# Stage borders of a two-layer decoder trunk: parts of the half product, semaphore clears, and the order of ScalarE's jobs

## The edit

It does six things. (1) The semaphore clears at each block's end go to SyncE, ScalarE and VectorE instead of four engines, the longest run of numbers first. (2) In both mixers' ends the half product of the feed-forward's first weight, once in one piece ahead of the last turn, is cut: five of its eight parts, a wait for the last sum, one part, the last turn, one part, a wait for VectorE's `x_lo`, one part. At the end of the first feed-forward the half product of the GLA mixer is cut likewise, and the sixth turn comes before the gate logits. (3) In a feed-forward the second weight's load goes ahead of the taps, its low part is made half by GpSimd and half by VectorE, and VectorE does so ahead of its first token difference. (4) In the down projection the x norms of tiles 2 and 3 and the high parts of tiles 1 to 3 (with VectorE's and TensorE's counterparts) move to later steps. (5) Behind the down projection ScalarE's x norms of tiles 6 and 7 come before the high parts of tiles 5 and 6, and VectorE's orders change with them. (6) In the last DeltaNet head ScalarE splits the output weight of index 4 after it scales the values.

```diff
@@ -59,7 +59,7 @@
         return made[-1]
 
     def clear():
-        engines = (nc.sync, nc.gpsimd, nc.scalar, nc.vector)
+        engines = (nc.sync, nc.scalar, nc.vector)
         numbers = sorted(s.num for s in made)
         first = 0
         runs = []
@@ -67,7 +67,7 @@
             if n == len(numbers) or numbers[n] != numbers[n - 1] + 1:
                 runs.append(range(numbers[first], numbers[n - 1] + 1))
                 first = n
-        for n, run in enumerate(runs):
+        for n, run in enumerate(sorted(runs, key=len, reverse=True)):
             engines[n % len(engines)].sem_clear(run)
         nc.all_engine_barrier()
 
@@ -112,9 +112,10 @@
         pool.tensor_tensor(self.w_lo[:, :], self.raw[:, :], self.w_hi[:, :].bitcast(F32), ALU.subtract) \
             .then_inc(self.s_lo, 1)
 
-    def half_product(self, pe):
-        pe.wait_ge(self.s_lo, 1)
-        for kt in range(KT):
+    def half_product(self, pe, tiles):
+        for kt in tiles:
+            if kt == 0:
+                pe.wait_ge(self.s_lo, 1)
             f = slice(kt * P, (kt + 1) * P)
             product3(pe, self.banks[:, 0:HALF], self.w_hi[:, f], self.w_lo[:, f], self.x_hi[:, kt, 0:HALF],
                      self.x_lo[:, kt, 0:HALF], kt == 0, kt == KT - 1)
@@ -239,6 +240,7 @@
     s_raw = [ahead.s_raw] + [sem(f"w_raw{i}") for i in range(1, FFN_RAWS)]
     s_step = [sem(f"step_operands_arrived{i}") for i in range(FFN_RAWS + 1)]
     s_hi, s_lo = ahead.s_hi, ahead.s_lo
+    s_value_low = sem("first_value_low")
     s_sum = sem("weight_sums")
     s_prod = sem("product_done")
     s_b12 = sem("far_tokens_used")
@@ -371,6 +373,8 @@
                 return
             if n >= FFN_RAWS:
                 sp.wait_ge(s_lo, raw_released(n - FFN_RAWS))
+            if n == FFN_RAWS + 1:
+                sp.wait_ge(s_value_low, 1)
             sp.dma_start(raw[n % FFN_RAWS][:, :], w_up[layer, n // 2 + n % 2 * FT]).then_inc(s_raw[n % FFN_RAWS], 16)
 
         def store_hidden(p):
@@ -416,8 +420,9 @@
             sp.wait_ge(s_xn, t + 1)
             sp.dma_start(x_out[t], xn[t % 2][:, :]).then_inc(s_xout[t % 2], 16)
 
+        load(1)
         sp.dma_start(taps[:, :, :], conv_w[layer]).then_inc(s_taps, 16)
-        for n in range(1, 6):
+        for n in range(2, 6):
             load(n)
         for p in range(FT):
             if p == FT - 1:
@@ -514,7 +519,10 @@
             combine(3, values[:, far], sums[:, 1, :], ALU.subtract, made + 2)
             lows((pair, A12))
 
-        for n in range(1, 2 * PLAIN):
+        pool.wait_ge(s_hi, 2)
+        pool.tensor_tensor(part_of(w_lo, 1)[:, near], raw[1][:, near], part_of(w_hi, 1)[:, near].bitcast(F32),
+                           ALU.subtract).then_inc(s_lo, 1)
+        for n in range(2, 2 * PLAIN):
             low(n, raw[n % FFN_RAWS][:, :])
         for s in s_rstore:
             pool.wait_ge(s, 16)
@@ -784,10 +792,10 @@
             near_m = {SEVENTH + 1: 0, SEVENTH + 2: 1, SEVENTH + 5: 2, SEVENTH + 7: 3}.get(d)
             if near_m is not None:
                 near_deviation(near_m)
-            near_x = {SEVENTH + 4: 0, SEVENTH + 6: 1, SEVENTH + 9: 2, FOURTH + 1: 3}.get(d)
+            near_x = {SEVENTH + 4: 0, SEVENTH + 6: 1, FOURTH: 2, FOURTH + 2: 3}.get(d)
             if near_x is not None:
                 x_deviation(near_x)
-            near_high = {SEVENTH + 8: 0, FOURTH + 2: 1, FOURTH + 3: 2, FOURTH + 4: 3}.get(d)
+            near_high = {SEVENTH + 8: 0, FOURTH + 1: 1, FOURTH + 4: 2, FOURTH + 5: 3}.get(d)
             if near_high is not None:
                 x_high(near_high)
         for j in range(NT // 2):
@@ -803,10 +811,10 @@
         x_high(4)
         x_deviation(5)
         far_deviation(7)
+        x_deviation(6)
         x_high(5)
-        x_deviation(6)
+        x_deviation(7)
         x_high(6)
-        x_deviation(7)
         x_high(7)
 
     @block.vector
@@ -988,6 +996,9 @@
                 dve.tensor_tensor(x_lo[:, ks, at], turned[TURNED_IN[t]][:, ks, :], plain32(x_hi[:, ks, at]),
                                   ALU.subtract).then_inc(s_free, 1)
 
+        dve.wait_ge(s_hi, 2)
+        dve.tensor_tensor(part_of(w_lo, 1)[:, far], raw[1][:, far], plain32(part_of(w_hi, 1)[:, far]), ALU.subtract) \
+            .then_inc(s_value_low, 1)
         dve.wait_ge(s_taps, 16)
         first_difference(0)
         for p in range(PLAIN):
@@ -1048,12 +1059,12 @@
                 elif after == 5:
                     near_right(n)
             near_m = {SEVENTH + 3: 0, SEVENTH + 5: 1, SEVENTH + 8: 2, FOURTH: 3}.get(d)
-            near_x = {SEVENTH + 5: 0, SEVENTH + 7: 1, SEVENTH + 10: 2, FOURTH + 2: 3}.get(d)
+            near_x = {SEVENTH + 5: 0, SEVENTH + 7: 1, FOURTH + 1: 2, FOURTH + 3: 3}.get(d)
             if near_x is not None:
                 x_normed(near_x)
             if near_m is not None:
                 m_normed(near_m)
-            near_low = {SEVENTH + 9: 0, FOURTH + 3: 1, FOURTH + 4: 2, FOURTH + 5: 3}.get(d)
+            near_low = {SEVENTH + 9: 0, FOURTH + 2: 1, FOURTH + 5: 2, FOURTH + 6: 3}.get(d)
             if near_low is not None:
                 x_low(near_low)
         for j in range(NT // 2):
@@ -1068,11 +1079,11 @@
         x_normed(5)
         m_normed(6)
         left_gain(7)
+        m_normed(7)
+        x_normed(6)
         x_low(5)
-        x_normed(6)
-        m_normed(7)
+        x_normed(7)
         x_low(6)
-        x_normed(7)
         x_low(7)
 
     @block.tensor
@@ -1087,6 +1098,8 @@
 
         def ready(n):
             pe.wait_ge(s_lo, n + 1)
+            if n == 1:
+                pe.wait_ge(s_value_low, 1)
             if n >= 2:
                 pe.wait_ge(s_conv, n - 1)
 
@@ -1220,7 +1233,7 @@
                 if d in (4 * HALVED - 1, 6 * HALVED - 1) and j < NT // 2 - 1:
                     last.then_inc(s_bank, 1)
             last.then_inc(s_prod, 1)
-            t = {SEVENTH + 7: 0, FOURTH: 1, FOURTH + 1: 2, FOURTH + 3: 3}.get(d)
+            t = {SEVENTH + 7: 0, FOURTH: 1, FOURTH + 3: 2, FOURTH + 4: 3}.get(d)
             if t is not None:
                 turn(t)
         held(0)
@@ -1228,16 +1241,19 @@
         held(2)
         turn(4)
         held(3)
+        turn(5)
         if lead is not None:
             pe.wait_ge(s_free, 4)
             lead.near_logits(pe, range(KT))
-        turn(5)
-        if lead is not None:
-            lead.half_product(pe, range(0, KT // 2))
+            lead.half_product(pe, range(0, 2))
         turn(6)
         if lead is not None:
-            lead.half_product(pe, range(KT // 2, KT))
+            lead.half_product(pe, range(2, 5))
         turn(7)
+        if lead is not None:
+            lead.half_product(pe, range(5, 6))
+            pe.wait_ge(s_free, NT)
+            lead.half_product(pe, range(6, KT))
 
 
 def constants(nc, ctx):
@@ -1708,8 +1724,13 @@
                 turn(n)
             pe.wait_ge(s_post, place(NT - 2) + 1)
             pe.wait_ge(s_free, max(place(t) for t in range(NT // 2)) + 1)
-            follows.half_product(pe)
+            follows.half_product(pe, range(0, 5))
+            pe.wait_ge(s_xn, NT)
+            follows.half_product(pe, range(5, 6))
             turn(NT - 1)
+            follows.half_product(pe, range(6, 7))
+            pe.wait_ge(s_free, NT)
+            follows.half_product(pe, range(7, 8))
 
     return Sync, Scalar, Pool, Vector, Tensor
 
@@ -2235,10 +2256,11 @@
                 if not final(h):
                     high(h, 4)
                 else:
-                    for kt_ in range(2, 5):
+                    for kt_ in range(2, 4):
                         ScalarTail.weight(act, kt_)
                 scale_values(h)
                 if final(h):
+                    ScalarTail.weight(act, 4)
                     ScalarTail.mixed_tile(act, 0)
                 if not final(h):
                     evict(h, 3, 0)
```

## The program it belongs to

```python
def conv_glu_ffn(h, w_up, conv_w, w_down):
    u = causal_depthwise_conv(h @ w_up, conv_w)      # 1024 -> 2 * 2816, 3 taps
    gate, val = jnp.split(u, 2, axis=-1)
    return (jax.nn.silu(gate) * val) @ w_down

def reference(x, ...):
    for layer in range(2):
        hn = rms_norm(x, mix_pre_norm[layer])
        m = gated_deltanet_mixer(hn, ...) if layer == 0 else gla_mixer(hn, ...)
        x = x + rms_norm(m, mix_post_norm[layer])
        f = conv_glu_ffn(rms_norm(x, ffn_pre_norm[layer]), ...)
        x = x + rms_norm(f, ffn_post_norm[layer])
    return x
```

## The kernel as it stood

| what | before |
|---|---|
| median of the timed runs | 2616.05 us |
| the profiled execution's own time | 2617.55 us |
| its span | 2616.1 us |
| TensorE matmuls (PE), busy | 2539.9 us (97%) |
| VectorE (DVE), busy | 1645.8 us (63%) |
| GpSimd (POOL), busy | 1312.4 us (50%) |
| ScalarE (ACT), busy | 1189.6 us (45%) |
| granted TensorE clock, mean | 0.993 |

### Profiler output for the unedited kernel

One profiled execution on the slowest core, in us unless ns is written; L12 is line 12 of the kernel. 1 busy time (PEld: TensorE's weight loads), 2 busy tenths in 40 slices (PEclk: granted clock), 3 DMA queues, 4 the chain that ended last, 5 costly groups with the idle time before them and its releaser, 6 DMA issues. The chain is left out here.

```text
span 2616.1 us, 34535 instructions
## 1 busy us (share of the span) xinstructions
PE 2539.9 (97%) x12557; PEld 2105.9 (80%) x12557; DVE 1645.8 (63%) x1797; ACT 1189.6 (45%) x1738; POOL 1312.4 (50%) x843
## 2 busy tenths in 40 slices
PE   7899999999899999999999899999999999999998
PEld 5788888888777788888887688788877888888887
DVE  5677666777167767667328657557457766676327
ACT  6445445545443444444446434434533444444444
POOL 2454335353502778775667111111503778785767
PEclk9999999999899999999999999999999999999999
DMA  3234444334443233324765211111523223224666
GB/s 136 61 115 138 128 124 133 84 119 118 127 144 118 77 109 98 112 93 140 235 226 192 83 35 47 32 48 35 160 104 110 90 96 114 97 101 155 220 216 217
DMA packets 123392, 313.06 MB, mean 120 GB/s; under 512 B 13473, under 2 KB 27361, under 8 KB 119937
## 3 DMA queue, kind: packets, MB, share of 16 engines
q1 hardware_dynamic: 119936, 288.31, 32.6%
q0 software_dynamic: 3328, 23.07, 4.6%
HBM read 247.33 MB, written 110.13 MB: 137 GB/s over the span
## 5 line engine op out<-in xcount | busy, mean ns | idle before, releaser
L527 POOL TENSOR_TENSOR f_wlo<-f_raw,f_whi 128x512 fp32r<-128x512 f32 x154 | 265.5, 1732 | 137.9 <-ACT f_whi L610 137.8
L484 POOL TENSOR_TENSOR f_wlo<-f_raw,f_whi 128x512 fp32r<-128x512 f32 (+1 forms) x122 | 198.0, 1624 | 235.5 <-ACT f_whi L579 235.5
L912 DVE TENSOR_TENSOR f_wlo<-f_raw,f_whi 128x512 fp32r<-128x512 f32 x154 | 149.5, 981 | 174.7 <-ACT f_whi L610 174.7
L610 ACT ACTIVATE f_whi<-f_raw 128x1024 fp32r<-128x1024 f32 x154 | 162.7, 1059 | 202.8 <-PE f_value L83 100.9
L484 POOL TENSOR_TENSOR f_wlo<-f_sums,f_whi 128x512 fp32r<-128x512 f32 x144 | 193.1, 1363 | 37.3 <-ACT f_whi L579 37.3
L81 PE MATMUL f_value<-x_hi,f_whi 128*128 128x512 f32 x416 | 162.9, 392 | 3.4 <-POOL f_wlo L484 1.9
L82 PE MATMUL f_value<-x_lo,f_whi 128*128 128x512 f32 x416 | 162.6, 391 | 0.0
L83 PE MATMUL f_value<-x_hi,f_wlo 128*128 128x512 f32 x416 | 162.5, 391 | 0.0
L653 ACT ACTIVATE f_kept<-f_part 128x512 f32<-128x512 f32 x108 | 64.5, 597 | 162.0 <-PE f_part L83 158.0
L2004 POOL TENSOR_TENSOR g_wlo_first<-g_raw_first,g_whi_first 128x1024 fp32r<-128x1024 f32 x15 | 36.7, 2445 | 183.2 <-ACT g_whi_first L2097 183.2
L579 ACT ACTIVATE f_whi<-f_sums 128x512 fp32r<-128x512 f32 x144 | 86.0, 623 | 89.3 <-POOL f_sums L490 89.3
(11 more groups left out here) (566 smaller groups left out, 7814.3 us busy)
## 6 DMA issues: line engine op xcount, KB each, us to landing
f_raw<-in_ffn_w_up SPq DMA_DIRECT2D x88, 512.0 KB, 3.8
f_raw<-operands_of SPq DMA_DIRECT2D x154, 256.0 KB, 2.8
f_raw<-w_sums SPq DMA_DIRECT2D x88, 256.0 KB, 3.0
w_sums<-in_ffn_w_down POOLq DMA_DIRECT2D x28, 768.0 KB, 8.4
f_raw<-in_ffn_w_down SPq DMA_DIRECT2D x66, 256.0 KB, 4.4
operands_of<-f_hid SPq DMA_DIRECT2D x22, 512.0 KB, 2.8
w_sums<-in_ffn_w_down SPq DMA_DIRECT2D x14, 768.0 KB, 7.8
w_sums<-w_sums SPq DMA_DIRECT2D x14, 768.0 KB, 6.7
```

The source lines that it names most:

```text
L484: pool.tensor_tensor(part_of(w_lo, k), source, part_of(w_hi, k).bitcast(F32), ALU.subtract) \
L527: pool.tensor_tensor(step_part(w_lo, more_lo, d)[:, far], source[:, far], step_part(w_hi, more_hi, d)[:, far].bitcast(F32), ALU.subtract). ...
L610: act.activation(step_part(w_hi, more_hi, d)[:, :], (raw + [last_raw])[r][:, :], ACT.Copy).then_inc(s_hi, 1)
L912: dve.tensor_tensor(step_part(w_lo, more_lo, d)[:, near], source[:, near], plain32(step_part(w_hi, more_hi, d)[:, near]), ALU.subtract).th ...
```

## Measured

Change in run time: +0.17%.

The changed kernel takes 2622.12 us (median of 16 runs, 2618.19 to 2624.62) beside 2617.02 us (16 runs, 2615.33 to 2622.65) for the kernel before on the same chip. The ratio is 1.0017 with an interval of 1.0009 to 1.0025, so about 4.5 us slower (5.1 us by the medians). The forecast was 2607 us in a range of 2600 to 2613.

A forecast was written before the change was run, and what follows sets the result against it. TensorE, its matmuls busy 97% of the span, was taken to bound the kernel, so only gaps and their half-rate clock counted. Terms: -5.5 - 4 - 4 + 5 - 0.5 = -9 us, giving 2607 us, range 2600 to 2613.

The forecast's parts named there:

- the price of the later VectorE chain: Start of each feed-forward: VectorE's first difference starts some 3 us later; 1 to 4 us lost per layer, 5 us together.
- the gains: Terms taken off the time: last DeltaNet head 5.5 us, fourth products 4, end of first feed-forward 4, clears 0.5.
- the 0.4 us that it took for a wait at the third tile: Feed-forward start: the chain to the first convolution already ends last at TensorE's third tile, 0.4 us in each layer.
- The sentence on the other side: About 2617 us if the VectorE chain costs 5 us or more per layer and the weight's DMA only stalls the scan later.
- Last DeltaNet head: Output weight split behind scaling: values start about 4 us earlier, scan follows, some slow clock goes; 5 to 6 us less.
- Start of the fourth products: ScalarE's x-norm job moved behind the bank copies: the 2.4 us gap and its slow stretch go; about 4 us less.
- End of the first feed-forward: Norm chain runs earlier in VectorE's order and parts of the half product fill the gap; 3 to 5 us less.
- Mixer borders: The parts at the two mixer borders shift work without moving the norm chain; about 0.
- Clears: Semaphore clears give a few tenths; 0.5 us less in the sum.

## Afterwards

### Why the prediction was wrong

**The cause of the slower time: the second weight of a feed-forward.** Its load was put ahead of that of the taps (the convolution's weights), and half of its low part was given to VectorE ahead of the first token difference. In the kernel before with this part alone the time is 2627.15 us beside 2617.8 us; in the changed kernel without it, 2612.6 us instead of 2622.12 us. It costs 9.3 to 9.5 us by the medians, and all the other parts together gain 5.2 us (2617.8 - 2612.6). The path is: VectorE's first difference starts 5.6 us behind the block's first product instead of 2.0 us; the chain from there to the end of the first convolution is as long as before (16.4 us for 16.5), so the convolution ends 22.0 us behind the first product instead of 18.5 us (22.1 for 19.0 in the second layer); TensorE reaches its third tile in the first layer 1.1 us sooner than before (17.9 us behind the first product for 19.0), as the half-rate clock behind the border is gone; it needs the convolution there, waits 4.3 and 4.4 us in the two layers where it waited for nothing, and loses some 1.8 us more in each at a granted clock of 0.50 behind the wait. With the old handling put back the convolution ends after 18.4 us and the third tile waits for nothing again. Set against that profile, the changed kernel loses 5.0 us in the first feed-forward and 5.1 us in the second between the block's first product and the end of the slow stretch, a little less than the wait and the slow clock make, since the waits for the second weight are shorter (1.6 us in sum for 2.5 us).

The Trainium skill, in "SBUF — State Buffer", section "Who interferes with whom", says that "a DVE instruction with two SBUF inputs contends with a GpSimd instruction that reads SBUF", and calls this "an exclusive lock". The trace agrees with it: 1.22 us for a VectorE operation on 128x1024 elements while GpSimd is idle, 3.28 to 3.45 us when it comes behind a subtraction of GpSimd of the same size. The contention does not explain the loss, though: it falls on other operations of the chain after the change, and the chain as a whole takes 16.4 us for 16.5.

**One step that failed: the price of the later VectorE chain, 5 us for 9.4.** The prediction said that VectorE's first difference would start some 3 us later and have half a subtraction ahead of it, that this chain ends last at TensorE's third tile, and priced that at 1 to 4 us in each layer, 5 us together. The path was right and the size off by almost two. Its own rows gave more than it put in the sum: 3 us and half of 1.22 us are 3.6 us, which is what the start was later by, and the sum took 2.5 us without a reason. And it put no slow clock into this term, though it counted slow clock in the gains: the half rate behind a gap of 4 us is some 1.8 us per layer. One reading was wrong without doing much harm: the 0.4 us that it took for a wait at the third tile is a wait of the seventh, and at the third VectorE had 0.5 us to spare. That a VectorE operation takes 3.30 us beside GpSimd for 1.22 us alone, which it brought in for the price, added nothing to the chain. The sentence on the other side, slower if the chain costs 5 us or more per layer, came nearest to what happened: about 4.7 us per layer, and 2622 us where it said 2617.

**The step that failed by more: the gains were set at 14 us and came to 5.2 us.** With gains of 14 us and the chain at 9.4 us the kernel would have been 4.6 us faster, inside the stated range; with gains of 5.2 us and the chain at 5 us it would have been as fast as before, outside of it. The prediction took each gap that closes, with its slow clock, off the end of the kernel; the gaps did close, and most of what they gave went to the next wait behind them. Where they went is read from the trace of the changed kernel with only the second weight's old handling put back, set against the kernel before at the same TensorE instructions. The differences of start, minus for earlier: +2.4 us by 72 us of the span (slow clock in the first pass), -0.8 us behind the last DeltaNet head, -0.9 us at the first value product of the feed-forward (801 us), -4.8 us at the fourth products, -1.5 us at the last product of the down projection, -6.3 us at the start of the GLA mixer, -5.8 us at the end. These are readings of one profile of each kernel; only the sum of 5.2 us is timed, and from 72 us on this profile gains 8.2 us. Point by point:

- *Last DeltaNet head, 5 to 6 us predicted: 3.2 us there (+2.4 to -0.8), 2.3 us in the changed kernel.* The part on the values was right: TensorE's wait for them went from 6.4 to 2.3 us, and the products of the scaled values start 4.1 us earlier against the turns ahead of them (663.00 to 670.45 before, 666.45 to 669.78 after). But the prediction let the scan follow whole. In the scan of the changed kernel the first new value loses 0.6 us (a wait of 1.5 us for 0.9, behind a mixed tile whose DMA holds ScalarE 1.56 us). And the half-rate clock, part of which was to go, stays as long as it was, 13.6 us at a granted clock of 0.50 in either kernel (665.5 to 679.1 before, 668.1 to 681.7 after), so with the products 4.1 us earlier it covers more of them. At the scan's third step the changed kernel's gain is 2.3 us (682.12 to 683.26, less the 3.45 us that the turns were later).
- *Start of the fourth products, 4 us predicted: won and mostly lost again.* The wait of 2.4 us fell to 0.3 us in the changed kernel and the slow clock behind it went, 3.9 us in all (-0.9 to -4.8). Within the next 35 us most of it is gone: waits for VectorE's low parts (1.9 us in three) and the later turns bring the difference back to -1.5 us. The changed kernel with the old places put back took 2622.39 us beside 2622.12 us.
- *End of the first feed-forward, 3 to 5 us predicted: the one gain that stayed whole, 4.8 us in both (-1.5 to -6.3).* In the changed kernel, from the last product of the down projection to the GLA mixer's first full product behind the border it takes 18.1 us (1451.40 to 1469.47) instead of 22.9 us (1445.21 to 1468.09). The last two turns no longer wait, and the gap at the restart is 0.79 us instead of 2.32 us.
- *Mixer borders, "about 0" predicted: about 0, in a way that the prediction did not see.* In the changed kernel the cut half product does fill the gap ahead of each restart (5.1 us of waits on TensorE's own sequencer became 1.5 us), and the first products behind it run at a clock of 1.00 instead of 0.50. With the old handling of the second weight this brings the difference at the first border to -2.3 us and then back to -0.9 us when TensorE meets its next operands (a wait of 2.0 us for GpSimd's low part).
- *Clears, 0.5 us predicted: nothing.* From VectorE's last operation of the mixer to the first product of the feed-forward it takes 1.2 us before and after (793.03 to 794.24, 794.16 to 795.38).

What stays open is the slow clock of the first 140 us: 0.98 in the profile before, 0.94 in those of the changed kernel and of the one with the old handling put back, 0.98 in that of the changed kernel with the down projection's old places, which takes as long as the changed kernel. It costs 2.4 to 3.5 us where it occurs, nothing of the change acts there but the clears at about 31 us, and the difference begins ahead of them, at about 24 us. Whether the timed runs have it can't be read from them, so it stays open whether the 3.0 us between the 8.2 us of this profile and the timed 5.2 us are this. The 9.4 us of the second weight don't rest on it, since the wait and the late convolution stand in every profile that has the split ahead of the difference.

### What to carry to other kernels

Work put ahead of a chain is priced by how much later the chain starts, less what the chain has to spare where it is waited for, and with the slow clock that the new gap brings. Before blaming longer operations for a late end, compare the chain as a whole: here single operations went from 1.22 to 3.31 us beside GpSimd and others from 3.28 back to 1.23 us, and the chain took 16.4 us for 16.5. In this kernel half a subtraction of 0.69 us on VectorE, and a load put ahead of a small one, cost 9.4 us, to save a wait of 2.5 us. And a wait that disappears on the bounding engine is only a gain once the next wait behind it is looked up: of some 14 us of waits and slow clock that were to go, 5.2 us came off the end.

### What the runs showed of the hardware that was not expected

- Both engines pay in the shared stretch, in turns: GpSimd's 128x1024 subtraction takes 2.42 us alone and 2.69 to 3.48 us beside VectorE, whose operations go from 1.22 to 3.30 and 3.45 us in the same stretch, and even the small subtraction of 0.69 us took 2.68 us when it came beside GpSimd. Started while the other is at work, an instruction ends about its own time after the other's end: in the changed kernel a GpSimd subtraction begun at 803.73 beside a VectorE operation that ended at 804.22 ended at 806.53, 2.31 us later, and the VectorE operation begun at 804.30 ended at 807.61, 1.08 us after that. The sum over the chain did not change with the order in which they met (16.4 and 16.5 us).
- A small transfer behind a big one comes late: with the second weight issued ahead of the taps, the operation that waits for the taps began 3.8 us behind the block's first product; with the taps first and no split, 1.9 to 2.0 us.
- Closing one gap did not save its half-rate stretch where another gap opened some 20 us later. Behind the border the granted clock went from 0.50 to 1.00, and behind the new gap at the third tile from 1.00 to 0.50; the half rate there cost some 1.8 us.
